# One turn a pair for the differential maps, and a new order of the key and softmax steps

## The edit

The columns of the differential queries and keys are reordered on the host, so that the two score banks of a pair hold map 1 and map 2, with the pair's two heads in the halves of the rows. VectorE scales map 2 by its inverse total and the sign (now minus lambda on all rows), then scales map 1 and adds. One turn a pair remains, and one copy out of the bank, by ScalarE. The bias tile holds a head's bias in its half of the rows and is half as large, and so are its load and GpSimd's additions to it. ScalarE's order in a differential step was squares, high parts of weights, exponentials, inverse, copy, high rows of the key, copy; it is now squares, high parts, inverse, copy, high rows, exponentials. VectorE now norms the key and makes its low rows ahead of scaling. The turn of a pair moves from chunk 6 of the unit two behind (and chunk 0 of the next) to chunk 3 of the unit three behind.

```diff
-        rel_bias = sb("rel_bias", [P, HEADS, NEAR])
+        w_f_parts = sb("w_f_parts", [P, CHUNKS, P], F32R)
         mask_at = at[0]
-        w_f_parts = sb_at("w_f_parts", [P, CHUNKS, P], bias_at, mask_at, F32R)
+        rel_bias = sb_at("rel_bias", [P, PAIRS, NEAR], bias_at, mask_at)
...
-        SCORE_AT, TURN_AT = 1, 6
+        SCORE_AT, TURN_AT = 1, 3
...
-                    runs = bass.AP(rel_rows.tensor, 0, [[1, OWN], [REL_COLS, HEADS], [1, NEAR]])
+                    runs = bass.AP(rel_rows.tensor, half * REL_COLS, [[1, OWN], [2 * REL_COLS, PAIRS], [1, NEAR]])
...
-                        heads = rel_bias[:, PAIRS * (n - 2):PAIRS * (n - 1), :]
-                        nc.gpsimd.tensor_tensor(heads, heads, d_mask[:, FAR:].unsqueeze(1).to_broadcast([P, PAIRS, NEAR]),
+                        pairs = rel_bias[:, 2 * (n - 2):2 * (n - 1), :]
+                        nc.gpsimd.tensor_tensor(pairs, pairs, d_mask[:, FAR:].unsqueeze(1).to_broadcast([P, 2, NEAR]),
                                                 ALU.add).then_inc(bias_ready, 1)
...
-                def turn_weights(n, g=0):
-                    s = score_of(n, g)
-                    if s:
-                        pe.wait_ge(pT_ready, s)
+                def turn_weights(n):
+                    if n:
+                        pe.wait_ge(pT_ready, n)
                     else:
                         pe.wait_ge(v_out, TILES)
-                    pe.wait_ge(diag_ready, s + 1)
+                    pe.wait_ge(diag_ready, n + 1)
                     for i in range(TILES):
                         t = nc.tensor.transpose(banks[:, PT_BANK, i * P:(i + 1) * P],
-                                                p_sb[:, s % P_RING, i * P:(i + 1) * P], ident)
+                                                p_sb[:, score_of(n) % P_RING, i * P:(i + 1) * P], ident)
...
                     after(u + 2, SCORE_AT, pair_scores, n)
-                    after(u + 2, TURN_AT, turn_weights, n, 0)
-                    after(u + 3, 0, turn_weights, n, 1)
-                after(VD_UNIT + 2, 2, diff_values, 0)
-                after(VD_UNIT + 2, 6, diff_values, 1)
+                    after(u + 3, TURN_AT, turn_weights, n)
+                after(VD_UNIT + 2, 6, diff_values, 0)
+                after(VD_UNIT + 2, 7, diff_values, 1)
...
-                def first_maps_out(n, g):
-                    act.wait_ge(pT_done, score_of(n, g) + 1)
+                def diff_weights_out(n):
+                    act.wait_ge(pT_done, n + 1)
                     act.wait_ge(o_done, n - PAIRS + 1)
-                    nc.scalar.copy(pT[:, n % PAIRS, :, g * OWN:(g + 1) * OWN],
-                                   turned_maps()[:, :, 0, :]).then_inc(pT_first, 1)
+                    nc.scalar.copy(pT[:, n % PAIRS].rearrange("p i t -> p (i t)"),
+                                   banks[:, PT_BANK, :]).then_inc(pT_ready, 1)
...
-                    if n >= 2:
+                    if 2 <= n <= PAIRS:
                         weights(0 if n == 2 else n - 1)
                     if n == 0:
                         own_forget_copies()
...
                         key_inverse(n)
                     if n == 2:
                         weights(1)
-                    if n > PAIRS:
-                        first_maps_out(n - 1, 0)
+                    if n > PAIRS + 1:
+                        diff_weights_out(n - 2)
                     if PAIRS <= n < 2 * PAIRS:
                         key_high_rows(n)
                     if n > PAIRS:
-                        first_maps_out(n - 1, 1)
+                        weights(n - 1)
+                diff_weights_out(2 * PAIRS - 1)
...
-                    nc.vector.tensor_scalar(sign[OWN:P], lam[OWN:P, 4:5], -LAMBDA_INIT, None,
-                                            ALU.add).then_inc(lam_step, 1)
+                    nc.vector.tensor_scalar(sign[:], lam[:, 4:5], -LAMBDA_INIT, None, ALU.add).then_inc(lam_step, 1)
...
                     if s >= P_RING:
-                        dve.wait_ge(pT_done, s - P_RING + 1)
+                        dve.wait_ge(pT_done, pair_of(s - P_RING) + 1)
                     if not fox_pair:
-                        if g == 0:
+                        if a == 0:
                             dve.wait_ge(bias_ready, (n - PAIRS) // 2 + 1)
-                        head, near = 2 * (n - PAIRS) + g, top_near[:, s - PAIRS:s - PAIRS + 1]
+                        near = top_near[:, s - PAIRS:s - PAIRS + 1]
                         for first, last, added_to, found in ((0, FAR, d_mask[:, 0:FAR], top[:, s:s + 1]),
-                                                             (FAR, SEQ, rel_bias[:, head, :], near)):
+                                                             (FAR, SEQ, rel_bias[:, n - PAIRS, :], near)):
                             t = nc.vector.tensor_tensor_reduce(out=p_sb[:, s % P_RING, first:last],
-                                                               in0=banks[:, S_BANKS[g], first:last], in1=added_to,
+                                                               in0=banks[:, S_BANKS[a], first:last], in1=added_to,
                                                                scale=1.0, scalar=LOWEST, op0=ALU.add, op1=ALU.max,
...
-                def weight_diag(n, g):
-                    s = score_of(n, g)
-                    if s == PAIRS:
+                def scale_weights(n):
+                    s = score_of(n)
+                    map1 = p_sb[:, s % P_RING, :]
+                    if n < PAIRS:
+                        dve.wait_ge(p_ready, s + 1)
+                        nc.vector.reciprocal(inv[:, s:s + 1], total[:, s:s + 1]).then_inc(t_inv, 1)
+                        dve.wait_ge(t_inv, n + 1)
+                        nc.vector.tensor_scalar(map1, map1, inv[:, s:s + 1], None, ALU.mult).then_inc(diag_ready, 1)
+                        return
+                    if n == PAIRS:
                         dve.wait_ge(lam_step, 6)
-                    dve.wait_ge(p_ready, s + 1)
-                    nc.vector.reciprocal(inv[:, s:s + 1], total[:, s:s + 1]).then_inc(t_inv, 1)
-                    dve.wait_ge(t_inv, s + 1)
-                    if n < PAIRS:
-                        nc.vector.tensor_scalar(p_sb[:, s % P_RING, :], p_sb[:, s % P_RING, :], inv[:, s:s + 1], None,
-                                                ALU.mult).then_inc(diag_ready, 1)
-                        return
-                    nc.vector.tensor_scalar(p_sb[:, s % P_RING, :], p_sb[:, s % P_RING, :], inv[:, s:s + 1], sign[:],
-                                            ALU.mult, ALU.mult).then_inc(diag_ready, 1)
-                def weights_out(n, g=0):
-                    dve.wait_ge(pT_done, score_of(n, g) + 1)
-                    if n < PAIRS:
-                        nc.vector.tensor_copy(pT[:, n % PAIRS].rearrange("p i t -> p (i t)"),
-                                              banks[:, PT_BANK, :]).then_inc(pT_ready, 1)
-                        return
-                    dve.wait_ge(pT_first, 2 * (n - PAIRS) + g + 1)
-                    both = pT[:, n % PAIRS, :, g * OWN:(g + 1) * OWN]
-                    nc.vector.tensor_tensor(both, both, turned_maps()[:, :, 1, :], ALU.add).then_inc(pT_ready, 1)
+                    map2 = p_sb[:, (s + 1) % P_RING, :]
+                    dve.wait_ge(p_ready, s + 2)
+                    nc.vector.reciprocal(inv[:, s:s + 2], total[:, s:s + 2]).then_inc(t_inv, 1)
+                    dve.wait_ge(t_inv, n + 1)
+                    nc.vector.tensor_scalar(map2, map2, inv[:, s + 1:s + 2], sign[:], ALU.mult,
+                                            ALU.mult).then_inc(map2_scaled, 1)
+                    dve.wait_ge(map2_scaled, n - PAIRS + 1)
+                    nc.vector.scalar_tensor_tensor(out=map1, in0=map1, scalar=inv[:, s:s + 1], in1=map2, op0=ALU.mult,
+                                                   op1=ALU.add).then_inc(diag_ready, 1)
+                def fox_weights_out(n):
+                    dve.wait_ge(pT_done, n + 1)
+                    nc.vector.tensor_copy(pT[:, n % PAIRS].rearrange("p i t -> p (i t)"),
+                                          banks[:, PT_BANK, :]).then_inc(pT_ready, 1)
...
                 for n in range(PAIRS, 2 * PAIRS + 1):
-                    if 1 <= n <= 2 * PAIRS:
-                        for g in range(tiles_of(n - 1)):
-                            score_max(n - 1, g)
-                        for g in range(tiles_of(n - 1)):
-                            weight_diag(n - 1, g)
+                    for a in range(tiles_of(n - 1)):
+                        score_max(n - 1, a)
+                    if n == PAIRS:
+                        scale_weights(n - 1)
                     if n < 2 * PAIRS:
                         key_norm(n)
-                    if 1 <= n <= 2 * PAIRS:
-                        if n == 2 * PAIRS:
-                            value_out(TILES, VD_UNIT)
-                        weights_out(n - 1)
```

(107 more changed lines are left out.)

## The computation

```python
def halves(a, g):
    a = a.reshape(B, S, N_HEADS_DIFF, 2, DIFF_HALF).transpose(0, 2, 3, 1, 4)
    return rms_norm(a, g).astype(f32)
...
def smap(q, k):
    l = jnp.einsum('bhqd,bhkd->bhqk', q, k) * diff_scale + bias
    return jax.nn.softmax(jnp.where(chunk_causal, l, NEG_INF), axis=-1)
a = smap(take(qd1), kd1) - lam * smap(take(qd2), kd2)
o_d = jnp.einsum('bhqk,bhkd->bhqd', a.astype(vd.dtype), vd)
...
h = h + hybrid_mixer(rms_norm(h), ...)      # 8 forgetting heads, 8 differential heads, then w_out
h = h + peer(rms_norm(h), ...)              # 8 heads choose 16 of 16384 experts a token: gathers
h = h + gate * (p @ w_ple)
```

## Where the time went without the edit

| what | value |
|---|---|
| time, median of 3 runs | 377.05 us (375.56 to 390.61) |
| profiled execution, its own time | 375.49 us |
| its span on the slowest core (core 6; all cores 370.5 to 373.7) | 373.7 us |
| busy: TensorE, VectorE, ScalarE, GpSimd | 67%, 56%, 29%, 32% |
| DMA, all queues | 105.62 MB, mean 283 GB/s |
| 94 to 114 us: TensorE busy, VectorE, ScalarE, GpSimd, DMA share | 18.41 of 20 us, 16.14, 14.67, 11.99, 0.17 |
| 114 to 128 us: the same | 14.00 of 14 us, 10.52, 6.63, 1.02, 0.68 |
| 128 to 146 us: the same | 17.90 of 18 us, 3.19, 1.65, 0.00, 0.88 |
| 170 to 374 us: the same | 91.89 of 204 us, 119.46, 35.26, 66.86, 0.93 |

### Its profile

The page is one execution under the profiler, slowest core; times in us unless marked ns, Lnnn a source line. Parts: engine busy times, 40 slices in busy tenths (PEclk is TensorE's granted clock), DMA queues, the critical chain, the costliest instruction groups (busy, mean ns, idle before and its releaser), DMA issues.

```text
span 373.7 us, 4984 instructions; the slowest of 8 cores (370.5 to 373.7 us)
## 1 busy us (share of the span) xinstructions
PE 252.1 (67%) x1850; PEld 139.2 (37%) x1850; DVE 210.0 (56%) x559; ACT 110.2 (29%) x244; POOL 120.6 (32%) x104
## 2 busy tenths in 40 slices
PE   7999899999989999796571555315334333334665
PEld 5787557777767775363110111001001000001222
DVE  2534935564887602565988844696454444444452
ACT  4552544675776201203412111121014000000023
POOL 4003372663661000146183443306234334340000
PEclk9999999999999999997555555555555555555869
DMA  7999986976109598999999999999999999999950
GB/s 165 279 287 310 361 237 189 295 266 213 56 2 321 180 288 284 313 328 307 330 331 351 335 341 344 341 341 334 326 322 346 337 342 344 343 344 341 322 182 30
DMA packets 20503, 105.62 MB, mean 283 GB/s; under 512 B 2752, under 2 KB 4328, under 8 KB 11776
## 3 DMA queue, kind: packets, MB, share of 16 engines
q0 software_dynamic: 9360, 67.11, 52.9%
q1 hardware_dynamic: 11120, 38.20, 32.9%
HBM read 105.03 MB, written 0.27 MB: 282 GB/s over the span
## 4 chain that ended last, share of the span: by engine, by line
DMA 50%; PE 32%; DVE 7%; issue 5%; POOL 2%; ACT 2%; SPq 1%; DVEq 0%; POOLq 0%; ACTq 0%
DMA turned_ring<-in_experts,idx 23%; DMA query_ring<-in_experts,idx 19%; PE banks L825 7%; DMA w_raw<-in_w_blocks 7%; PE banks L644 3%; PE banks L646 3%; PE banks L645 3%; PE banks L990 2%; PE banks L650 2%; PE banks L660 2%; PE banks L652 2%; PE banks L651 2%; DMA x_raw<-in_x_t 2%; PE banks L727 1%; DVE p_sb L1491 1%
## 5 line engine op out<-in xcount | busy, mean ns | idle before, releaser
L554 POOL DMA_INDIRECT first_ring<-in_experts,idx x30 | 36.0, 1199 | 90.4 <-PE banks L990 44.9
L990 PE MATMUL banks<-first_ring,spread 128*32 128x256 f32 x240 | 31.5, 617 | 44.5 <-DVE spread L1726 44.4
L1716 DVE CUSTOM_DVE_ANT_0 first_ring<-x_dup,first_ring 128x1024 f32<-128x1024 f32 x30 | 36.6, 1222 | 26.9 <-DMA first_ring<-in_experts,idx 26.9
L1205 ACT ACTIVATE act_z<-z 128x1 f32<-128x1 f32 x64 | 12.8, 203 | 131.7 <-DVE z L1716 131.6
L990 PE MATMUL banks<-turned_ring,spread 128*32 128x256 f32 x192 | 25.3, 624 | 30.9 <-DVE spread L1726 30.9
L1716 DVE CUSTOM_DVE_ANT_0 turned_ring<-x_dup,turned_ring 128x1024 f32<-128x1024 f32 x24 | 29.4, 1223 | 25.8 <-DMA turned_ring<-in_experts,idx 25.8
L554 POOL DMA_INDIRECT turned_ring<-in_experts,idx x23 | 24.2, 1054 | 30.8 <-PE banks L990 22.2
L990 PEld LDWEIGHTS banks<-first_ring,spread 128*32 128x32 f32 x240 | 5.9, 138 | 68.2 <-DVE spread L1726 67.5
L513 POOL TENSOR_TENSOR w_lo<-w_raw,w_hi 128x1024 fp32r<-128x1024 f32 x11 | 27.0, 2461 | 7.6 <-ACT w_hi L1009 7.6
L990 PE MATMUL banks<-query_ring,spread 128*32 128x256 f32 x80 | 10.8, 634 | 27.2 <-DVE spread L1726 27.2
L644 PE MATMUL banks<-nT_hi,w_hi 128*128 128x512 f32 x64 | 26.9, 420 | 2.3 <-POOL w_lo L513 1.7
(11 more groups left out here) (243 smaller groups left out, 517.4 us busy)
## 6 DMA issues: line engine op xcount, KB each, us to landing
w_raw<-in_w_blocks SPq DMA_DIRECT2D x15, 512.0 KB, 9.6
wq_sb<-in_w_q SPq DMA_DIRECT2D x4, 1024.0 KB, 15.0
w_o<-in_w_out SPq DMA_DIRECT2D x4, 1024.0 KB, 10.5
w_query<-in_w_query SPq DMA_DIRECT2D x2, 2048.0 KB, 10.4
w_query_late<-in_w_query SPq DMA_DIRECT2D x2, 2048.0 KB, 13.9
x_sb<-in_x SPq DMA_DIRECT2D x4, 512.0 KB, 12.9
x_raw<-in_x_t SPq DMA_DIRECT2D x3, 512.0 KB, 10.3
w_g_first<-in_w_gate SPq DMA_DIRECT2D x1, 1536.0 KB, 9.8
```

Of the source, the lines that this page charges most:

```text
L554: nc.gpsimd.indirect_dma_start(out=gathered_rows(j, 0, 2 * D), out_offset=None, in_=experts, in_offset=bass.IndirectOffsetOnAxis(ap=idx[:, ...
L990: t = nc.tensor.matmul(banks[quarter(r), Y_BANKS[j // GROUP_PICKS], 0:QUARTER_D], spread[:, j % 2, :], gathered_rows(j, D + r * QUARTER_D, ...
L1205: nc.scalar.activation(act_z[:, j:j + 1], z[:, j:j + 1], ACT.Gelu).then_inc(act_ready, 1)
L1716: nc.vector.tensor_tensor_reduce(out=rows_in, in0=x_dup[j // GROUP_PICKS][:], in1=rows_in, scale=1.0, scalar=0.0, op0=ALU.mult, op1=ALU.ad ...
```

## A guess before measuring

TensorE was taken to bound 94 to 141 us, saturated DMA after. Turns (1.8 us) and waits (2.1 us) go, at most 3.9 us; returning waits leave 2.3 us, net 2 us: 374.9 us, range 372.8 to 377.4.

## On the chip

The kernel needs nearly the same time, 0.49% less.

The changed kernel takes 375.45 us (median of 21 runs) against 377.22 us before: ratio 0.9951, 95% interval 0.9933 to 0.9969. By the ratio that is 1.85 us faster, 1.2 to 2.5 us by the interval; the two medians differ by 1.77 us. Some executions of either kernel have cores disturbed at a lower clock: the medians count them, the ratio leaves them out, and as cores 0, 1, 4 and 5 were disturbed in the profiled execution of the changed kernel, all its rows are of core 6, which also gave the rows of before. Its span there is 369.9 us.

What follows compares the result with a forecast made beforehand.

Steps and rivals of the forecast that it cites:

- only TensorE's time and waits count: From 94 to 141 us TensorE runs nearly without a gap and its end is the stage's end; DMA is saturated afterwards.
- Four turns at 0.45 us: Differential pairs on TensorE: two turns become one per pair, four go at about 0.45 us with the slower product, 1.8 us.
- 2.1 us of waits go: TensorE waits of 0.5 us before the turn at 99.96, 1.2 us before that at 111.36, 0.3 us before scores at 113.12.
- 1.6 us come back: New TensorE waits: 1.0 us for the first low rows, 0.4 us for the first single turn, 0.2 us at the means.
- The expected 1.0 us for the first low rows: TensorE was to wait 1.0 us for the first key low rows in the new order.
- The first single turn: TensorE was to wait 0.4 us for the first single turn of a pair.
- at the means: TensorE was to wait 0.2 us at the means, which stand behind the next key's squares and wait for GpSimd.
- 2.3 us at the end of the projections: Gain left when TensorE finishes the projections, after the returning waits are taken from at most 3.9 us.
- The first query weights leave only 0.7 us earlier: Query weights issued at 124.00 wait for the last score maximum, come about 0.7 us earlier; some gain may be lost.
- The other side: Dependent scalings collide with GpSimd twice, 1.9 us each, ahead of the single turns; gain gone, 378.5 us; no separate chance.

## Afterwards

### Why the prediction was right, and where a term was off

The main cause: TensorE reaches the end of the projections 1.83 us sooner after the first differential scores (44.32 us in place of 46.15 us), and the kernel ends 1.85 us sooner (ratio 0.9951, interval 0.9933 to 0.9969). What TensorE saves is the work of the four turns that went, 0.45 us each, 1.8 us; its waits stay about the same in sum, 2.1 us before and 2.0 us after.

That they stay the same takes both halves of the change. With the single turn in the old order of ScalarE and VectorE the waits grow to about 4.1 us: the stretch took 46.50 us and the kernel 0.9998 of before. With the new order and two turns they shrink to about 0.9 us, and the stretch took 45.14 us. With both it took 44.32 us. The single turn takes work off TensorE but puts a longer chain on VectorE, which in the old order stood in front of the next key; the new order moves that chain out of the key's way.

A wait is counted here from one start to the next, against the usual 0.23 us of a product or the usual distance of the same instructions without a wait. The profile shows less idle time (1.59 us before, 0.98 us after), because it shows a product as 0.39 us long and so counts the first 0.16 us of each wait as busy.

Point by point:

- *That only TensorE's time and waits count between the first differential scores and the end of the projections, and that they reach the end of the kernel.* Right. The prediction read it from the issue of the late query weights, which follows the last projection at once, and from DMA at 9 tenths behind it. 26 spare products late in the stretch (+5.88 us) moved the ratio to before from 0.9951 to 1.0121, 6.4 us; each turn done five times (+5.21 us) moved it to 1.0119, 6.3 us. For a small delay it is less plain: with each turn done twice the stretch was 1.33 us longer and the ratio 0.9953 (0.9923 to 0.9984), where one for one gives 0.9986. A single trace can't follow 1.8 us to the end: from that issue to the last instruction cores of one kernel differ by 2 to 3 us (230.9 to 232.8 us before, 230.1 to 233.1 us on cores 2, 3, 6 and 7 after).
- *Four turns at 0.45 us, 1.8 us of TensorE.* Right. With each turn done five times, 20 transposes took 2.13 us to the next start where 4 took 0.38 us, 0.44 us for each turn more. The stretch grew by less, 1.33 us for 4 more turns and 5.21 us for 16, 0.33 us each, because they filled waits: with the 16 no idle time was left. Nor is the fall of TensorE's busy time, 1.22 us, the price of the four turns, as busy time holds parts of waits.
- *2.1 us of waits go and 1.6 us come back, net 0.5 us.* This is the term that was off. The 2.1 us are there, by starts: 0.51, 1.24 and 0.32 us. But about 2.0 us came back, so the net was 0.1 us. The places differ too. The expected 1.0 us for the first low rows did not come; 1.0 us came at the next pair's instead, where VectorE's low rows took 2.48 us for the two instead of 1.40 us. The first single turn waited 0.13 us and not 0.4 us, the second 0.28 us, and at the means it was 0.5 us and not 0.2 us. That the sum came near, with one place missed and another not foreseen, is in part luck.
- *2.3 us at the end of the projections.* It was 1.83 us, and the 0.4 us more of waits that came back is nearly all of the difference.
- *The first query weights leave only 0.7 us earlier, which might cost some of the gain.* They left 0.68 us earlier (28.55 in place of 29.23 us into the stretch), and nothing was seen lost: 1.85 us at the end for 1.83 us in the stretch, with 0.7 us of uncertainty.
- *The other side, two collisions of the scaling with GpSimd ahead of the turns.* In the changed kernel map 2's scaling took 0.55 us in all four pairs, and only one dependent sum was held up, at 1.74 us in place of 0.75 us; the turn behind it waited 0.28 us. Two collisions are what happens without the new order. There the scaling took 1.39 and 2.62 us in two of the four pairs, TensorE stood 3.1 us for the key's low rows, and the gain was gone.

The three waits of the kernel before, by starts, rest on these rows of TensorE, core 6:

```profile
99.22 0.39 PE L646 MATMUL banks<-nT_hi,w_lo 128*128 128x512 f32 x1
109.89 0.40 PE L652 MATMUL banks<-w_hi,nT_lo 128*128 128x512 f32 x1
112.32 0.40 PE L652 MATMUL banks<-w_hi,nT_lo 128*128 128x512 f32 x1
113.55 0.50 PE L705 MATMUL banks<-k_parts,q_low 64*128 64x512 f32 x2
```

The turns at 99.96 and 111.36 start 0.74 and 1.47 us after the product before them, against the usual 0.23 us. From 112.32 over the scores' high products to 113.55 it is 1.23 us, where the scores before them took 0.91 us for the same (102.73 to 103.64).

The collision, as the trace of the changed kernel's core 6 shows it, VectorE and then GpSimd:

```profile
106.61 0.69 DVE L1423 TENSOR_TENSOR kT<-banks,k_ri 128x512 f32<-128x512 f32 x1 [1.41 <-ACT k_ri L1091]
107.99 2.48 DVE L1437 TENSOR_TENSOR k_parts<-kT,k_parts 64x512 fp32r<-64x512 f32 x2 [0.69 <-ACT k_parts L1117]
...
111.28 1.74 DVE L1495 SCALAR_TENSOR_TENSOR p_sb<-p_sb,inv 128x512 f32<-128x512 f32 x1
```

```profile
102.73 1.75 POOL L531 TENSOR_TENSOR k_lo<-k_sq,k_hi 128x512 fp32r<-128x512 f32 x1 [3.94 <-ACT k_hi L1083]
104.44 4.77 POOL L512 TENSOR_TENSOR w_lo<-w_raw,w_hi 128x1024 fp32r<-128x1024 f32 x2
111.19 1.29 POOL L531 TENSOR_TENSOR k_lo<-k_sq,k_hi 128x512 fp32r<-128x512 f32 x1 [1.98 <-ACT k_hi L1083]
```

The first of these low rows ends only after GpSimd's low parts have ended at 109.21 (104.44 + 4.77), and the sum of the maps only after the key's low part has ended at 112.48 (111.19 + 1.29). So the new order did not take the collision away; it moved it from a scaling in front of the key to low rows and a sum that delay TensorE less.

### What to carry to other kernels

When a change takes work from the saturated engine but lengthens a chain on another, look at what stands behind that chain in the other engine's queue. Here the same single turn, 1.8 us less work for TensorE, lengthened the stretch by 0.35 us with the next key behind the scaling (46.15 to 46.50 us), and shortened it by 0.8 us with the key in front (45.14 to 44.32 us).

Measure a small change by a stretch inside the trace that starts and ends on the bounding engine: it differed by 0.1 us at most between cores at full clock, where the kernel's time scattered by more than a microsecond. One large dose (here +5.9 us) then shows whether the stretch reaches the end.

Price a short instruction in a pipelined stream from the starts, its own to that of the next, with the slower product behind it. Here the fall of busy time (0.31 us a turn) and the growth of the stretch when turns were added (0.33 us) both came out below the 0.44 to 0.45 us that the starts give: the first counts parts of waits as busy, and in the second the added work fills waits.

### What the runs showed of the hardware

- VectorE's scaling of a 128x512 tile in SBUF takes 0.55 us alone and 2.43 or 2.62 us when GpSimd is at its two-input low parts, and ends some 0.3 us after GpSimd does (107.95 + 2.43 = 110.38 in the kernel before, with GpSimd's low parts from 105.16 for 4.93 us). Key low rows (two SBUF inputs) and the sum of the maps (two SBUF inputs, 0.75 us alone, 1.74 us here) were held in the same way, while the key's norm, which reads one of its inputs from PSUM, took 0.69 us beside GpSimd. The Trainium skill, SBUF — State Buffer, section "Who interferes with whom", says that a VectorE instruction with two SBUF inputs contends with a GpSimd instruction that reads SBUF, that one in a two-port mode contends with GpSimd, and that whoever issues first has the shared ports for the whole instruction while the other is blocked. By that rule, the trace agrees in both directions: GpSimd's low part at 102.73 took 1.75 us instead of 1.29 us, started while VectorE was summing maps (from 102.58 for 0.75 us).
- A turn of four 128x128 float32 blocks takes 0.45 us of the stream when it stands alone, the slower product behind it included, and 0.44 us for each one set behind another (20 transposes in 2.13 us, 4 in 0.38 us), though the profile shows 0.27 us for each single transpose.
- TensorE's idle time as the profile shows it is less than its waits in a stream of products: a gap of 0.88 us from start to start, 0.65 us more than usual, stands as 0.49 us idle.
